# Second gate tile stepped between x tiles, second mixer gate in two column halves, key norms by Newton step

**Trace summary.** How to read it: one execution, slowest core, us unless ns; L and a number is a source line. 1 busy time by engine, 2 the same in 40 slices (tenths; PEclk the granted TensorE clock), 3 DMA queues, 4 the chain that set the end, 5 groups by cost and what they waited for, 6 DMA issues and landing times. The chain is left out here.

```text
span 567.7 us, 9722 instructions; the slowest of 8 cores (561.8 to 567.7 us)
## 1 busy us (share of the span) xinstructions
PE 547.3 (96%) x4087; PEld 468.0 (82%) x4087; DVE 392.5 (69%) x491; ACT 211.4 (37%) x298; POOL 42.2 (7%) x25
## 2 busy tenths in 40 slices
PE   7999899999999999999999999999999999999985
PEld 7999899999999999999999999985987846533330
DVE  3899897897988889797988886572866795100000
ACT  4747323442433444142433432053723666130010
POOL 0021300000000000000000000051183200000000
PEclk9999899999999999999999999999999999999999
DMA  7993105311414241321314231399998869999995
GB/s 197 335 311 104 38 1 174 135 63 51 152 59 149 75 150 46 140 76 48 147 67 144 66 130 39 121 285 328 296 335 277 255 211 315 345 335 304 336 327 218
DMA packets 31211, 101.99 MB, mean 180 GB/s; under 512 B 3648, under 2 KB 5184, under 8 KB 31168
## 3 DMA queue, kind: packets, MB, share of 16 engines
q1 hardware_dynamic: 30624, 100.84, 54.1%
q10 hardware_dynamic: 544, 0.54, 0.3%
HBM read 100.56 MB, written 0.26 MB: 178 GB/s over the span
## 5 line engine op out<-in xcount | busy, mean ns | idle before, releaser
L648 PE MATMUL ps<-xo_hi,slot_lo 128*128 128x264 f32 x288 | 81.6, 283 | 0.0
L1660 DVE SCALAR_TENSOR_TENSOR h<-ps,h 128x528 f32<-128x528 f32 x80 | 56.1, 701 | 26.7 <-PE ps L815 17.4
L648 PE MATMUL ps<-xo_hi,w_op_b 128*128 128x264 f32 x252 | 71.6, 284 | 1.0 <-DVE hid L1711 0.6
L648 PE MATMUL ps<-xo_lo,w_op_b 128*128 128x264 f32 x252 | 71.8, 285 | 0.0
L648 PE MATMUL ps<-xo_lo,w_op_a 128*128 128x264 f32 x252 | 71.6, 284 | 0.0
L648 PE MATMUL ps<-xo_hi,w_op_a 128*128 128x264 f32 x252 | 71.4, 283 | 0.2 <-DVE silu L1711 0.2
L648 PEld LDWEIGHTS ps<-xo_hi,slot_lo 128*128 128x128 f32 x288 | 54.2, 188 | 0.0
L1316 ACT ACTIVATE hid_hi<-hid 128x528 fp32r<-128x528 f32 x22 | 14.2, 647 | 105.7 <-DVE hid L1727 99.9
L815 PE MATMUL ps<-hid_lo,down_hi 128*128 128x264 f32 x256 | 52.0, 284 | 0.0
L815 PE MATMUL ps<-hid_hi,slot_lo 128*128 128x264 f32 x256 | 51.9, 284 | 0.0
L815 PE MATMUL ps<-hid_hi,down_hi 128*128 128x264 f32 x256 | 51.6, 283 | 0.0
(11 more groups left out here) (311 smaller groups left out, 1184.6 us busy)
## 6 DMA issues: line engine op xcount, KB each, us to landing
slot<-weights SPq DMA_DIRECT2D x162, 512.0 KB, 12.0
slot<-weights SPq DMA_DIRECT2D x19, 384.0 KB, 15.9
slot<-weights SPq DMA_DIRECT2D x8, 448.0 KB, 4.0
h<-xT SPq DMA_DIRECT2D x8, 264.0 KB, 7.8
slot<-weights SPq DMA_DIRECT2D x5, 256.0 KB, 8.2
m_k<-rot ACTq DMA_DIRECT2D x2, 264.0 KB, 10.2
na_bias<-bias SPq DMA_DIRECT2D x1, 416.0 KB, 12.9
out<-merged SPq DMA_DIRECT2D x1, 256.0 KB, 2.0
```

The source lines that it names most:

```text
L648: mm = nc.tensor.matmul(dst, x, y, start=first and n == 0, stop=last and n == 2)
L1660: stt(two(h[:, m, :]), banks(b), 0.5, two(h[:, m, :]), mul, add).then_inc(h_added, 1)
```

**Old kernel.**

| what | us |
| --- | --- |
| time, median of two runs | 569.43 |
| the profiled execution's own time | 569.48 |
| its span (slowest core) | 567.7 |
| PE busy | 547.3 (96%) |
| DVE busy | 392.5 (69%) |
| ACT busy | 211.4 (37%) |
| POOL busy | 42.2 (7%) |

**Computes.**

```python
h = h + 0.5 * swiglu(rmsnorm(h, ffn1_norm), w_gate, w_up, w_down)       # FF 2816
xn = rmsnorm(h, mix_norm)
c_q, c_kv, k_r, q_na, k_na, v_na, g_a, g_b = split(xn @ w_in)
o_a = mla_mixer(c_q, c_kv, k_r, ...)    # k = rmsnorm(k over 96 columns of each head)
o_b = na_mixer(q_na, k_na, v_na, ...)   # 8 x 16 neighbourhood + 16 meta keys, relative bias
merged = sigmoid(g_a) * (o_a @ w_branch_a) + sigmoid(g_b) * (o_b @ w_branch_b)
h = h + merged @ w_out
h = h + 0.5 * swiglu(rmsnorm(h, ffn2_norm), ...)
```

**Patch.** Ramp: four steps (x tiles 0 to 3) of the second gate tile g1 are done between x tiles 3 and 4 of g0 and u0, so g1's piece is loaded and split in halves like those of g0 and u0; the squares of x for its norm are taken between the splits and no longer after all of them; at the end of the plain tiles VectorE's list is reordered, and one scaling moves from GpSimd to it.

Attention: the second gate's columns are split in two jobs of four pieces each, gbx ahead of the first latent tile and gb where it was; the reciprocal and root of the key norms become Ln, Exp (scale -0.5) and Square on ScalarE and one Newton step of two operations on VectorE; product and maximum of the scores are one VectorE instruction; kr3, scores 2 and 3 and values 1 come earlier in TensorE's list; ScalarE's table loads are placed by hand; two buffers move, and the slots change a little.

```diff
-    late = ("q:0 hT:2 ga:3 ssx:1 rot:2 nk:1 rs:2 tq:0 lat0:3 uq:0 lat1:1 nks:2 lss:0 nv:3 uk0:1 uk1:2 kr0:0 uk2:1 "
-            "kr1:0 uk3:2 kr2:3 uv0:1 tmq:2 NS:0 kr3:3 S0:2 S1:3 gb:0 T0:2 S2:3 T1:1 uv1:2 uv2:0 NT:1 S3:3 V0:2 T2:0 "
-            "NV:1 V1:3 T3:0 V2:2 bb:1 V3:3 baa:0 ba:0 tm0:2 outa:1 tm1:3 outb:1 outc:1 out:1 tX0:2 G0a:0 tX1:3 G0b:0 "
+    late = ("q:0 hT:2 ga:3 ssx:1 rot:2 nk:1 rs:2 tq:0 gbx:3 lat0:2 uq:0 lat1:1 nks:2 lss:0 nv:3 uk0:1 uk1:2 kr0:0 uk2:1 "
+            "kr1:0 uk3:2 kr2:3 uv0:1 kr3:3 tmq:2 NS:0 S0:2 S1:3 gb:0 S2:3 T0:2 uv1:1 T1:0 S3:3 uv2:2 NT:1 V0:0 T2:2 "
+            "NV:1 V1:0 T3:3 V2:2 bb:1 V3:3 baa:0 ba:0 tm0:2 outa:1 tm1:3 outb:1 outc:1 out:1 tX0:2 G0a:0 tX1:3 G0b:0 "
...
-    pieces += [(f"nv.{k}", PIECE, "nv") for k in range(DK // 2)]
+    pieces += [(f"nv.{k}", PIECE, "nv") for k in range(2)]
+    pieces += [(f"gbx.{k}", PIECE, "gbx") for k in range(DK // 2)]
+    pieces += [(f"nv.{k}", PIECE, "nv") for k in range(2, DK // 2)]
...
-    pieces += [(f"gb.{k}", PIECE, "gb") for k in range(DK)]
+    pieces += [(f"gb.{k}", PIECE, "gb") for k in range(DK // 2)]
...
-                (gate_at + 4 * SPLIT, 4 * PIECE, last_down, "nv"),
+                (gate_at + 4 * SPLIT, 4 * PIECE, last_down, None),
...
-                (sq_at, 2 * TILE, "S3", None),
+                (sq_at, 8 * PIECE, "S3", None),
...
                 elif m == 3:
+                    load_half_of(2, 0)
                     load_half_of(0, 1)
                     load_half_of(1, 1)
-            for c in range(2, len(FIRST_SPLITS)):
+            load_half_of(2, 1)
+            for c in range(3, len(FIRST_SPLITS)):
                 load(c)
...
-            for k, n in [(0, "g0"), (1, "g0"), (0, "u0"), (1, "u0")] + [(k, n) for k in range(2, DK) for n in ("g0", "u0")]:
+            half = DK // 2
+            for k, n in ([(0, "g0"), (1, "g0"), (0, "u0"), (1, "u0")] + [(k, n) for k in range(2, half) for n in ("g0", "u0")]
+                         + [(k, "g1") for k in range(half)] + [(k, n) for k in range(half, DK) for n in ("g0", "u0")]):
...
+            def gate_half(job_name):
+
+                p = begin(job_name)
+                pe.wait_ge(ev("xg_own"), 1)
+                for k in range(DK):
+                    arrived(pe, f"{job_name}.{k // 2}")
+                    c = SPLIT * (k % 2)
+                    mm = halves(f"{job_name}.{k // 2}", p, k, QUARTER, xg_own[:, k, :],
+                                ((c, c + QUARTER), (c + QUARTER, c + SPLIT)), k == 0, k == DK - 1)
+                    if k % 2:
+                        end(mm)
...
+            gate_half("gbx")
             latent("lat0")
...
             values_up(0)
+            key_sums(3)
...
-            key_sums(3)
             scores(0)
             scores(1)
-            pe.wait_ge(ev("xg_own"), 1)
-            own_projection("gb", SPLIT)
-
+            gate_half("gb")
+            scores(2)
             turn_probs(0)
-            scores(2)
+            values_up(1)
             turn_probs(1)
-            values_up(1)
+            scores(3)
             values_up(2)
...
-            def key_rms(n):
+            def key_root(n):
+
                 released(act, f"kr{n}")
-                nc.scalar.activation(rk_m[:, n, :], rk_m[:, n, :], root, bias=eps[:, 0:1], scale=1.0 / QK
-                                     ).then_inc(ev("key_rms_ready"), 1)
+                if n > 0:
+                    act.wait_ge(ev("key_rstd_ready"), n)
+                own.after(nc.scalar.activation(key_y[:], rk_m[:, n, :], ACT.Ln, scale=1.0 / QK))
+                own.after(nc.scalar.activation(key_y[:], key_y[:], ACT.Exp, scale=-0.5))
+                nc.scalar.activation(key_ysq[:], key_y[:], square).then_inc(ev("key_root_ready"), 1)
...
+            def last_silu():
+
+                eng.wait_ge(silu_done, 2 * PLAIN)
+                c = slice(2, 4)
+                tt(silu[:, c, :], silu[:, c, :], two(rstd[:]), mul).then_inc(silu_scaled, 1)
...
             split_lo("d0")
             split_lo("d1")
+            last_silu()
+            split_lo("d2")
+            plain_hid(3)
+            split_lo("d3")
+            hidden_lo(1, True)
             xo_rest(0)
+            add_down(PLAIN - 1, 0)
...
             def key_rstd(n):
-                eng.wait_ge(ev("key_rms_ready"), n + 1)
-                own.after(recip(rk_m[:, n, :], rk_m[:, n, :]))
+
+                eng.wait_ge(ev("key_root_ready"), n + 1)
+                own.after(stt(rk_m[:, n, :], rk_m[:, n, :], -0.5 / QK, key_ysq[:], mul, mul))
+                stt(rk_m[:, n, :], rk_m[:, n, :], 1.5, key_y[:], add, mul).then_inc(ev("key_rstd_ready"), 1)
+                eng.wait_ge(ev("key_rstd_ready"), n + 1)
...
-                frees(tt(two(prob[:, n % 2, :]), pair(JOB_PAIR[f"S{n}"]), two(rk_m[:, n, :]), mul), f"S{n}")
+                largest = neg_max[:, PAIRS + n:PAIRS + n + 1]
+                frees(nc.vector.tensor_tensor_reduce(two(prob[:, n % 2, :]), pair(JOB_PAIR[f"S{n}"]), two(rk_m[:, n, :]),
+                                                     1.0, NEG, mul, ALU.max, largest), f"S{n}")
                 released(eng, f"S{n}")
-                nc.vector.tensor_reduce(neg_max[:, PAIRS + n:PAIRS + n + 1], prob[:, n % 2, :], AX.X, ALU.max,
-                                        negate=True).then_inc(ev("m_max_ready"), 1)
+                nc.vector.tensor_scalar(largest, largest, -1.0, None, mul).then_inc(ev("m_max_ready"), 1)
```

More of the change, by code:

```diff
@@ L62 @@
 PT_LAST = T - 4 * P
+SIGMOIDS, ROOTS = "sigmoid_and_others", "sqrt_and_others"
+LOGS_EXPONENTS, SILUS = "natural_log_exp_and_others", "silu_and_others"
 WARM_UP = 16
@@ L180 @@
 SPLIT_NO = {n: k for k, n in enumerate(splits())}
+KEY_HI_ORDER = ("lat0", "lat1", "nv.0", "nv.1", "nv.2", "uk", "nv.3")
 KEY_PIECES = ("lat0", "lat1") + tuple(f"nv.{k}" for k in range(DK // 2)) + ("uk", "uv")
@@ L344, in build @@
         k_sq = mid.new("k_sq", [P, 2, T])
+        key_y = at("key_y", hid_at + 4 * PIECE, [P, T])
+        key_ysq = at("key_ysq", hid_at + 4 * PIECE + TILE, [P, T])
         mixer = Region(h_at, DK * TILE)
@@ L376, in build @@
         gate_a = at("gate_a", gate_at, [P, SPLIT])
-        gate_b = at("gate_b", gate_at + 4 * SPLIT, [P, SPLIT])
-        merged_b = at("merged_b", gate_at + 8 * SPLIT, [P, SPLIT])
+        gate_b = at("gate_b", silu_at + 4 * 4 * HALF, [P, SPLIT])
+        merged_b = at("merged_b", hid_hi_at + 12 * SPLIT, [P, SPLIT])
         h2_sq = merged_b
@@ L381, in build @@
         na_PT = at("na_PT", na_PT_at, [P, 2, PAIRS, P])
-        assert gate_at + 12 * SPLIT <= silu_at and 8 * PAIRS * P <= 4 * 4 * HALF and place[0] <= nc.sbuf_usable_end
+        assert 4 * SPLIT <= TILE and 8 * PAIRS * P <= 4 * 4 * HALF and place[0] <= nc.sbuf_usable_end
         last_up, last_down = f"b{DUOS - 1}.3", f"d{DUOS - 1}.7"
@@ L441, in build @@
         load_x = [sem(f"load_x{m}") for m in range(DK)]
-        load_half = [sem(f"load_first_half{c}") for c in range(2)]
+        load_half = [sem(f"load_first_half{c}") for c in range(3)]
         load_gain, load_mat, load_c = sem("load_gain"), sem("load_mat"), sem("load_c")
@@ L520, in parts @@
         def parts(c):
-            n = 2 if c < 2 else 1
+            n = 2 if c < 3 else 1
             return [slice(PIECE // n * k, PIECE // n * (k + 1)) for k in range(n)]
@@ L568, in first_number @@
         def first_number(c, part):
-            return 2 * part + c + 1
+            return 3 * part + c + 1
         def split_hi(name):
@@ L629, in key_split_hi, with key_hi_done, key_split @@
             job(eng, hi_place[name][1])
-            copy(key_hi[name][:], slot(name)[:]).then_inc(ev(f"{name}_hi_done"), 1)
+            copy(key_hi[name][:], slot(name)[:]).then_inc(key_hi_done(name)[0], 1)
+        def key_hi_done(name):
+            return (ev("uv_hi_done"), 1) if name == "uv" else (ev("key_hi_done"), KEY_HI_ORDER.index(name) + 1)
+        def key_split(name):
+            c = KEY_PIECES.index(name)
+            return (ev("lat_w_split"), c + 1) if c < KL else (ev("key_w_split"), c - KL + 1)
         def key_split_lo(eng, name):
-            eng.wait_ge(ev(f"{name}_hi_done"), 1)
+            eng.wait_ge(*key_hi_done(name))
             eng.tensor_tensor(lo_part(name)[:], slot(name)[:], key_hi[name][:], ALU.subtract
-                              ).then_inc(ev(f"{name}_split"), 1)
+                              ).then_inc(key_split(name)[0], 1)
         def key_weight(name, cols):
@@ L641, in key_arrived @@
         def key_arrived(eng, name):
-            eng.wait_ge(ev(f"{name}_split"), 1)
+            eng.wait_ge(*key_split(name))
         def three_products(dst, w, r, first, last):
@@ L750, in _ @@
             begin("u0")
-            for k, n in [(0, "g0"), (1, "g0"), (0, "u0"), (1, "u0")] + [(k, n) for k in range(2, DK) for n in ("g0", "u0")]:
+            half = DK // 2
+            for k, n in ([(0, "g0"), (1, "g0"), (0, "u0"), (1, "u0")] + [(k, n) for k in range(2, half) for n in ("g0", "u0")]
```

(107 more changed lines are left out.)

**After the run.** New time over old: 0.9872, so faster.

The changed kernel takes 562.46 us (median; 561.71 to 563.63) where the kernel before takes 569.55 us: a ratio of 0.9872, interval 0.9859 to 0.9885, so 7.1 to 7.3 us less. The profiled execution took 562.75 us with a span of 560.9 us; before it was 569.48 and 567.7 us.

What follows compares the result with a forecast made beforehand. TensorE bounds the kernel up to the second feed-forward part, the weight stream the end; 1 + 2 + 1.5 + 3 = 7.5 us off 569.4 gives 562 us. Adverse case 573 us; chance within 2% 0.86, faster 0.12, slower 0.02.

Steps and rivals of the forecast that it cites:

- The tail: Weight stream from 430 us to the end: four slots freed earlier remove 3 of PE's 4.2 us weight waits.
- The end of the plain tiles: After the plain tiles: splitting the down piece sooner removes 2 us of PE's 2.2 and 0.8 us waits.
- Attention: Key norms and score maximum: less VectorE work, but only PE's waits can go, 1.5 us.
- The ramp: Kernel start: four second-gate steps fill PE's 1.7 us of waits for split x tiles, 1 us gained.

**Why the prediction was right in its sum, and where its terms were not.**

The forecast was 562 us, 7.5 us off, and the time is 562.46 us. That it came out to half a microsecond is luck: one term was sized 2.3 us too small, and two others gave the mean of the cores nothing where 3.5 us had been forecast. (The mean of the cores came down by 5.7 us at the last product, the slowest core, which is the metric, by 6.9 us.) The mechanism with the largest share was right. It is the main cause of the gain: half of the second gate's weights are used some 50 us earlier, so the weight stream goes on where it had stood, and TensorE waits less for its last pieces.

**The tail, forecast 3 us: right in mechanism, too small.** The second gate's weights had sat in eight slots until late in attention. With half of them used before the latent tiles, four slots come free early, and the stream, which stood part of the time between 430 and 460 us, works on: 225 GB/s before, 298 after, 2.2 MB more, four pieces, as forecast. From 475 to 545 us the DMA engines were busy all the time in both kernels (312 to 343 GB/s on core 2), so the lead lasts to the last pieces: at 550 us 2.2 MB more had landed than before. The Trainium skill, page "DMA: Bandwidth & Descriptors", section "Where 436 GB/s comes from", puts the limit of one core's share of HBM at about 358 GB/s. The trace agrees for these long stretches, of which the fastest, 343 GB/s, is 4% under it; over three microseconds, 88 to 91 us, core 2 moved 392 GB/s.

The stretch from the turn of the second hidden chunk to the last product fell from 24.7 to 19.4 us, mean of the cores, 5.3 us and not 3. I had summed only TensorE's listed waits, 4.2 us, and taken most of that. Awaited pieces cost more: four products that start from an empty pipeline take 1.08 us, and in an unbroken row of 28 they take 6.23 / 7 = 0.89 us, so eight awaited pieces hide another 1.5 us. How much there was to gain, the cores show that do not wait for weights: on them the stretch takes 18.6 us, in the changed kernel (four cores) as with the reciprocals put back (all eight). So the kernel before lost 6.1 us there on the mean, 6.8 us on its slowest core, and the change left 0.8 us of the mean.

That this is the main cause is shown from both sides. With the gate put back into one late job, and all else changed, the ratio to the kernel before was 0.9948 (0.9927 to 0.9968) in place of 0.9872: 4.3 us lost. With the gate split alone put into the kernel before, it was 0.9926 (0.9912 to 0.9940): 4.2 us won. That is 4.2 to 4.3 of the 7.3 us; by the intervals each of the two can be a microsecond off.

**The end of the plain tiles, forecast 2 us: wrong, it gave nothing.** I took it that splitting the last down piece sooner would remove TensorE's waits of 2.2 and 0.8 us. They went, and 1.7 + 2.2 us came further on, in the first job of the seven-product scheme. There TensorE waits first for ScalarE's copy of a product, which stands behind splits of weights that VectorE's sums had held up, and then for a middle sum that VectorE takes only after three more splits of weights. With VectorE's old list put back, the kernel took 0.9857 (0.9834 to 0.9879) of the time before, no worse than the full change, and its mixers began 1.8 us sooner. The step that failed: I read who was waited for, and took what was pushed back on the same engine for work that nobody waits for.

**Attention, forecast 1.5 us: its size held on half of the cores, and was 0 on the mean.** The norms did get short (3.45 us of VectorE became 0.71 + 0.71), as did the maximum. On the four cores whose clock stayed up, the mixers up to the turn of the merged outputs took 103.2 to 103.4 us, where the mean before was 104.6 and no core's clock fell there: 1.3 us less. The other four fell to half speed for 6.8 us and took 105.9 to 106.2 us, and that brought the mean back to 104.6. The step that failed is one the sum left out: it has no term for TensorE's clock. With the gate in one late job no core's clock fell in attention, and it took 103.3 us on the mean. The early gate half is in the matter all the same: it takes some 3.5 us of work out from between scores and turns. In the kernel before, split alone, it made attention 1.8 us longer; with norms, maximum and order changed too, what is left of the hole is two waits, 1.4 and 1.1 us, around which the clock falls. That these waits cause the falls is not shown, since four cores had them and did not fall.

The short norms are still needed: with root and reciprocal put back alone, the ratio was 0.9995 (0.9974 to 1.0015), as the new order leaves TensorE idle under each reciprocal, and attention takes 110.3 us. The Trainium skill, page "VectorE: DVE Perf Modes", section "Walkthrough: the 8-slice pipeline in each mode", says that VectorE's reciprocal is done by divide operations repeated eight times, not by a Newton step. The trace has it as the slow one, 3.45 us against 0.71 us for an instruction of two multiplications over the same 528 columns; that the repeats are the reason, no run shows.

**The ramp (part of the second gate tile done between the tiles of x), forecast 1 us: about right, rather too small.** The norm's sums began 1.6 us sooner on the mean (24.6 against 26.2 us); they stand one step of 0.73 us earlier in the new list, so some 0.9 us are real there. Ahead of the mixers, the kernel with VectorE's old list at the end of the plain tiles differs from the kernel before by the ramp and by where ScalarE loads its tables, and its mixers began 2.2 us sooner (379.7 against 381.9 us). Part of that is the clock: three cores of the kernel before ran at half clock for 3.4 us from 63 to 66 us on, and none did there in that run; measured from the four cores of the kernel before that had no fall at all ahead of the mixers (381.3 us), 1.6 us are left. In the full change the longer stall after the plain tiles takes 1.8 us of it back, and 0.4 us is left. No run had the ramp alone.

**What stays open.** The 3.1 us between the split alone (0.9926) and the full change (0.9872) are not shared out by experiment. By the traces, mean of the cores, 1.8 us are attention, 1.1 the tail, where two more slots may count (0.9901, 0.9878 to 0.9924, without them), and 0.8 the time before the mixers.

**What to carry to other kernels.**

Where weights stream through slots and the end waits for them, look upstream for the stretch in which the stream stands, and for the pieces that hold slots through it: using four of them early was worth 4.2 us, though no product was saved. Independent work that is moved out of a chain of short dependent steps leaves a hole, so shorten that chain together with the move. And before an engine's list is reordered to remove one wait, ask which later operation on that engine is pushed back, and who waits for it.

**What the runs showed of the hardware.**

TensorE's granted clock fell to half (1.2 of 2.4 GHz) after waits that look small. In the changed kernel cores 1, 5, 6 and 7 fell for 6.8 us in attention, some 0.5 us before or after the end of the second of two waits, 1.4 and 1.1 us, that end 2 us apart, with short products between and behind them; cores 0, 2, 3 and 4 had the same waits and did not fall there. Core 6 first. Each line is a stretch in us: its length, the busy time of PE, of PE's weight loads, of DVE, ACT and POOL, each with its number of instructions, then TensorE's granted clock (PEclk, 1.00 is 2.4 GHz), the busy share of the DMA engines and GB/s:

```profile
460.00:467.00 7.00, 7.00 (x50) 4.99 (x48) 5.99 (x12) 4.58 (x11) 0.00 (x0) 1.00 1.00 302
...
475.00:477.00 2.00, 2.00 (x36) 1.80 (x36) 0.00 (x0) 0.75 (x2) 0.00 (x0) 0.50 0.96 326
475.00:488.00 13.00, 13.00 (x147) 8.53 (x145) 1.54 (x3) 6.27 (x12) 0.00 (x0) 0.85 1.00 337
```

and core 2 of the same execution:

```profile
92.00:96.00 4.00, 2.30 (x15) 2.30 (x16) 3.47 (x4) 1.59 (x2) 0.00 (x0) 0.86 0.48 158
...
475.00:488.00 13.00, 12.53 (x130) 7.17 (x127) 2.39 (x5) 5.87 (x11) 0.00 (x0) 1.00 1.00 333
```

A fall cost some 2.8 us of attention, the distance between the two groups of cores. With the change's extra room for weights taken back alone (one slot comes free later, another holds one piece less), the cores show it by length: 103.2 us without a fall, 104.7 with one of 3.4 us, 106.0 with 6.8, 107.7 with 10.2. Not all of it reaches the end. Three of the four cores that fell ended at 555.5 to 556.0 us, no later than those that did not (556.1 to 556.9), because a core that comes later to the last weights waits less for them: from the turn of the second hidden chunk on the cores that fell took 18.6 us, the others 19.5 to 20.3. The fourth, core 6, had begun the mixers 1.8 us after those three and was the slowest of all, at 557.6 us.

The four cores that did not fall in attention were those that had fallen for 3.4 us at 95 us, after the waits of 1.7 and 2.2 us where the plain tiles end. That is no rule: with that room taken back, three cores fell in both places, two in attention alone, two at 95 us alone and one in neither. Small waits alone don't decide it either. With the old list at the end of the plain tiles the waits in attention were the same, 1.3 and 1.1 us, and one core of eight fell, for 10.2 us; it was the slowest, its last product at 557.5 us, the others' at 551.5 to 554.0. So a kernel with many small waits can carry a cost that no list of waits shows, and it differs from core to core.
